# Two-layer mixer and expert kernel: one modulation section summed in 128 equal columns, another moved behind the heads, and norms and splits made chunk by chunk

**Profiler page.** How to read it: one execution, slowest core, us unless ns; L and a number is a source line. 1 busy time by engine, 2 the same in 40 slices (tenths; PEclk the granted TensorE clock), 3 DMA queues, 4 the chain that set the end, 5 groups by cost and what they waited for, 6 DMA issues and landing times.

```text
span 2075.0 us, 37673 instructions
## 1 busy us (share of the span) xinstructions
PE 2010.1 (97%) x14115; PEld 1865.1 (90%) x14115; DVE 1514.4 (73%) x2587; ACT 1005.5 (48%) x1317; POOL 20.6 (1%) x23
## 2 busy tenths in 40 slices
PE   7989899999999999999999999999999999999997
PEld 7987799999999888888899999999999998888886
DVE  4776569896887666666679766688878866666665
ACT  2541344445555444444446554444555554444443
POOL 0030000000000000000000000000000000000000
PEclk6999999999999999999999999999999999999999
DMA  6735557776556677777644545677765567777773
GB/s 241 287 116 193 199 175 239 233 230 219 190 184 209 224 241 243 238 242 239 232 162 149 187 162 179 200 237 232 233 205 178 188 216 238 241 240 242 241 245 133
DMA packets 134443, 440.03 MB, mean 212 GB/s; under 512 B 14912, under 2 KB 15168, under 8 KB 130496
## 3 DMA queue, kind: packets, MB, share of 16 engines
q1 hardware_dynamic: 116480, 406.06, 59.7%
q10 hardware_dynamic: 17856, 32.51, 4.2%
HBM read 402.86 MB, written 35.65 MB: 211 GB/s over the span
## 4 chain that ended last, share of the span: by engine, by line
PE 92%; DVE 4%; ACT 1%; DMA 1%; issue 1%; SPq 0%; DVEq 0%; ACTq 0%
PE ps L539 28%; PE ps L540 27%; PE ps L541 27%; PE ps L770 3%; PE ps L692 1%; PE ps L575 1%; DVE ring_lo L367 1%; PE ps L525 1%; PE ps L746 1%; PE ps L686 1%; ACT ring_hi L361 1%; PE ps L532 0%; DVE arena L1201 0%; DMA ring<-in_down 0%; PE ps L708 0%
## 5 line engine op out<-in xcount | busy, mean ns | idle before, releaser
L367 DVE TENSOR_TENSOR ring_lo<-ring,ring_hi 128x1024 fp32r<-128x1024 f32 x632 | 774.5, 1227 | 304.4 <-ACT ring_hi L361 301.8
L361 ACT ACTIVATE ring_hi<-ring 128x1024 fp32r<-128x1024 f32 x632 | 668.6, 1058 | 645.5 <-PE ps L541 564.3
L539 PE MATMUL ps<-h_hi,ring_lo 128*128 128x256 f32 x2816 | 805.3, 286 | 29.1 <-DVE h_lo L1212 14.7
L541 PE MATMUL ps<-h_hi,ring_hi 128*128 128x256 f32 x2816 | 792.9, 282 | 0.0
L540 PE MATMUL ps<-h_lo,ring_hi 128*128 128x256 f32 x2816 | 792.8, 282 | 0.0
L539 PEld LDWEIGHTS ps<-h_hi,ring_lo 128*128 128x128 f32 x2816 | 534.6, 190 | 33.0 <-issue 24.1
L540 PEld LDWEIGHTS ps<-h_lo,ring_hi 128*128 128x128 f32 x2816 | 535.1, 190 | 0.4 <-issue 0.2
L541 PEld LDWEIGHTS ps<-h_hi,ring_hi 128*128 128x128 f32 x2816 | 534.1, 190 | 0.0
L540 PE MATMUL ps<-ring_lo,w_hi 128*128 128x512 f32 x1024 | 398.3, 389 | 0.0
L541 PE MATMUL ps<-ring_hi,w_hi 128*128 128x512 f32 x1024 | 398.3, 389 | 0.0
L539 PE MATMUL ps<-ring_hi,w_lo 128*128 128x512 f32 x1024 | 398.3, 389 | 0.0
(11 more groups left out here) (255 smaller groups left out, 1318.3 us busy)
## 6 DMA issues: line engine op xcount, KB each, us to landing
ring<-in_down SPq DMA_DIRECT2D x256, 512.0 KB, 4.3
ring<-in_up SPq DMA_DIRECT2D x256, 512.0 KB, 3.6
ring<-in_w_in SPq DMA_DIRECT2D x80, 512.0 KB, 3.6
kept_z<-wf ACTq DMA_DIRECT2D x124, 256.0 KB, 3.1
xT<-kept_z SPq DMA_DIRECT2D x124, 256.0 KB, 4.1
arena<-in_w_ada SPq DMA_DIRECT2D x24, 1024.0 KB, 8.2
ring<-in_wq SPq DMA_DIRECT2D x32, 512.0 KB, 3.8
ring<-in_w_out_ssd SPq DMA_DIRECT2D x8, 512.0 KB, 4.2
```

Source lines behind the costliest of these rows:

```text
L361: nc.scalar.activation(ring_hi[:, part_slot(m), :], ring[:, slot(m), :], ACT.Copy).then_inc(S("high"), 1)
L367: ns.tensor_tensor(ring_lo[:, part_slot(n), :], ring[:, slot(n), :], ring_hi[:, part_slot(n), :].bitcast(fp32), ALU.subtract)\
L539: mm(psum, s_lo, m_hi, start=start, stop=False)
L541: return mm(psum, s_hi, m_hi, start=False, stop=stop)
```

**Old kernel.**

| what | value |
|---|---|
| time, median of 3 | 2082.06 us |
| profiled execution: its own time, its span | 2076.78 us, 2075.0 us |
| PE busy | 2010.1 us (97%) |
| DVE, ACT, POOL busy | 1514.4, 1005.5, 20.6 us |
| DMA | 440.03 MB, mean 212 GB/s |
| chain that ended last | PE 92%, DVE 4% |
| granted PE clock, 16 to 18 us, 18 to 20, 20 to 48 | 1.00, 0.57, 0.50 |
| granted PE clock, 52 to 54 us, 54 to 58 | 0.90, 1.00 |
| granted PE clock, 110 to 115 us, 221 to 235, 235 to 240 | 0.54, 0.82, 0.50 |
| PE busy in 105 to 110 us, 178 to 182, 221 to 235 | 2.31, 0.03, 4.46 us |
| DMA share in 8 to 28 us, 28 to 44 | about 1.01, 0.32 |

**Reference program.**

```python
c_act = jax.nn.silu(c)
mod = (c_act @ w_ada[l] + b_ada[l]).reshape(Bsz, N_MOD, D_MODEL)
shift_m, scale_m, gate_m, shift_f, scale_f, gate_f = [mod[:, i] for i in range(N_MOD)]

h = modulate(rmsnorm(x, norm_mix[l]), shift_m, scale_m)      # h * (1 + scale) + shift
proj = h @ w_in[l]
y_pool = pool_mixer(...)       # trailing means over 2, 4, 8, 16 tokens, minus the token
y_ssd = ssd_mixer(...)         # convolution, 16 heads in two chunks of 128 tokens, rmsnorm
y = jnp.concatenate([y_pool, y_ssd], axis=-1) @ w_out[l]
x = x + gate_m[:, None, :] * y

h = modulate(rmsnorm(x, norm_ffn[l]), shift_f, scale_f)
q = (hf @ w_query).reshape(T, PEER_HEADS, 2, D_KEY // 2)     # opens the expert layer
```

**Change tried.**

- Section 1: each of the 64 products moves one column of `cact` 128 times over, into 128 equal columns of banks 5 and 6. The evacuation reads every 128th column.
- The modulated input is made chunk by chunk: ScalarE writes the high part straight from the normalized input, VectorE the full value and the low part, and TensorE waits for each chunk. The input norm writes to `sq` instead of `hT`.
- Section 2 leaves the `w_in` stage. Its chunks are summed behind the heads, four ahead of the norm of their output and four behind it; its partition sum stands after the first SSD block of `w_out`. The partition sum of section 3 moves behind the last block. The loads move with them.
- `w_out` takes three pool blocks ahead of the first SSD block instead of two, and six banks instead of four.
- The query norm squares in pieces of 4, 2, 1 and 1 chunks, and is applied, shifted and split chunk by chunk; one weight block's low part is made ahead of it instead of three.
- GpSimd makes the pooled means in ten operations over all groups at once instead of one group after the other.

```diff
-        ADA_AT = {0: (0, 4096), 2: (0, 4096), 3: (24640, 12288), 4: (0, 8192), 5: (20544, 12288)}
+        ADA_AT = {0: (0, 4096), 2: (24640, 12288), 3: (0, 8192), 4: (20544, 24640), 5: (8192, 12288)}
...
-        W_OUT = [("pool", 0), ("pool", 1), *[("ssd", m) for m in range(4)], ("pool", 2), ("ssd", 4), ("ssd", 5),
-                 ("pool", 3), ("ssd", 6), ("ssd", 7)]
+        W_OUT = [("pool", 0), ("pool", 1), ("pool", 2), *[("ssd", m) for m in range(6)], ("pool", 3),
+                 ("ssd", 6), ("ssd", 7)]
+        W_OUT_BANK = (0, 1, 2, 3, 4, 5, 0, 1)
...
# SyncE
-                    if i in (1, 3, 5, 7):
-                        if i == 1:
-                            sp.wait_ge(S("ada_acc"), 1)
-                        ada_load(2, i // 2)
                     if i in (9, 11):
                         sp.wait_ge(S("ada_ps"), 1)
-                        ada_load(3, 2 + (i - 9) // 2)
+                        sp.wait_ge(S("ada_acc"), 1)
+                        ada_load(2, 2 + (i - 9) // 2)
...
-                        ada_load(3, 0)
-                        ada_load(3, 1)
+                        ada_load(2, 0)
+                        ada_load(2, 1)
                     b = n - first["w_out"]
-                    if label == "w_out" and 3 <= b < 7:
+                    if label == "w_out" and 3 <= b < 5:
                         if b == 3:
                             sp.wait_ge(S("y_gated"), KC)
                             sp.wait_ge(S("pool_out"), 1)
-                        ada_load(4, b - 3)
-                    if label == "w_out" and 8 <= b:
+                        ada_load(3, 2 * b - 6)
+                        ada_load(3, 2 * b - 5)
+                    if label == "w_out" and 5 <= b < 9:
+                        if b == 5:
+                            sp.wait_ge(S("ada_acc"), 2)
+                        ada_load(4, b - 5)
+                    if label == "w_out" and b in (10, 11):
                         if b == 10:
                             sp.wait_ge(S("ada_acc"), 3)
                         ada_load(5, b - 8)
+                    if n in (first["wq0"] + 1, first["wq0"] + 3):
+                        ada_load(5, (n - first["wq0"]) // 2)
...
# TensorE
                 for c in range(KC):
-                    last = mm(PS[7][:, KC + j:KC + j + 1], ada_direct[:, j, c * P:(c + 1) * P], cact[:, c:c + 1],
-                              start=(c == 0), stop=(c == KC - 1))
+                    last = mm(PS[5 + j // 4][:, j % 4 * P:(j % 4 + 1) * P], ada_direct[:, j, c * P:(c + 1) * P],
+                              cact[:, c:c + 1].to_broadcast([P, P]), start=(c == 0), stop=(c == KC - 1))
...
-                split_linear(w_in_block(i), PS[i % 3][:, 0:T], tag="mix" if i == 0 else None)
+                split_linear(w_in_block(i), PS[i % 3][:, 0:T], chunk_sem="part_split" if i == 0 else None)
...
             pe.wait_ge(S("tok_ready"), 1)
-            ada(2)
...
-            pe.wait_ge(S("mod_ready"), 3)
...
-                if (kind, i) == ("ssd", 5):
-                    ada(3)
+                if (kind, i) == ("ssd", 0):
+                    ada(2)
+            ada(3)
             ada(4)
...
-                    norm_sum("ffn0")
+                    for c in range(KC):
+                        pe.wait_ge(S("ffn0_sq"), c + 1)
+                        last = mm(PS[6][:, 0:T], ones, sq[:, c, :], start=(c == 0), stop=(c == KC - 1))
+                    last.then_inc(S("sumsq"), 1)
...
# ScalarE
-            split_h("mix", hT[:, :, :])
+            act.wait_ge(S("mod_ready"), 2)
+            act.wait_ge(S("x_scaled"), 1)
+            for c in range(KC):
+                A_(h_hi[:, c, :], sq[:, c, :], ACT.Identity, scale=mod[:, KC + c:KC + c + 1], bias=mod[:, c:c + 1])\
+                    .then_inc(S("part_high"), 1)
...
-                    norm_act("ffn0", xT[:, :, :], x_sem, (HC, KC), first_blocks=first["wq0"])
-                    split_h("ffn0", hT[:, :, :])
+                    for a, b in ((0, 4), (4, 6), (6, 7), (7, 8)):
+                        act.wait_ge(S(x_sem), b)
+                        A_(sq[:, a:b, :], xT[:, a:b, :], ACT.Square).then_inc(S("ffn0_sq"), b - a)
+                    make_high(act, first["wq0"])
+                    make_high(act, first["wq0"] + 1)
+                    act.wait_ge(S("sumsq"), NORMS.index("ffn0") + 1)
+                    A_(rstd, PS[6][:, 0:T], ACT.Sqrt, bias=epsc[:, 0:1], scale=1.0 / D).then_inc(S("rms"), 1)
+                    make_high(act, first["wq0"] + 2)
+                    act.wait_ge(S("mod_ready"), 5)
+                    for c in range(KC):
+                        act.wait_ge(S("ffn0_made"), c + 1)
+                        A_(h_hi[:, c, :], hT[:, c, :], ACT.Identity, bias=mod[:, 3 * KC + c:3 * KC + c + 1])\
+                            .then_inc(S("part_high"), 1)
...
# VectorE
-            for f in range(2):
-                for c in range(f * HC, (f + 1) * HC):
-                    last = TS(hT[:, c, :], hT[:, c, :], mod[:, KC + c:KC + c + 1], mod[:, c:c + 1],
-                              ALU.mult, ALU.add)
-                link(last, "norm_done")
-            split_low("mix", hT[:, :, :])
+            for c in range(KC):
+                link(TS(hT[:, c, :], sq[:, c, :], mod[:, KC + c:KC + c + 1], mod[:, c:c + 1], ALU.mult, ALU.add))
+                dve.wait_ge(S("part_high"), c + 1)
+                TTn(h_lo[:, c, :], hT[:, c, :], h_hi[:, c, :].bitcast(fp32), ALU.subtract).then_inc(S("part_split"), 1)
...
-            ada_chunk(2, 0)
...
-                if i < 23:
-                    ada_chunk(2, i - 17)
...
-            for c in range(6, KC):
-                ada_chunk(2, c)
...
-            ada_out(2)
...
             dve.wait_ge(S("y_gated"), KC)
+            for c in range(HC):
+                ada_chunk(2, c)
 
             norm_dve("ssd", mixT[:, NPOOL:, :], mixT[:, NPOOL:, :], lambda c: col("ssd_norm", c))
+            for c in range(HC, KC):
+                ada_chunk(2, c)
+            ada_out(2)
...
+            def ffn0_low(c):
+                dve.wait_ge(S("part_high"), KC + c + 1)
+                STT(h_lo[:, c, :], hT[:, c, :], mod[:, 3 * KC + c:3 * KC + c + 1], h_hi[:, c, :].bitcast(fp32),
+                    ALU.add, ALU.subtract).then_inc(S("part_split"), 1)
...
-                    for j in range(RING):
-                        make_low(dve, v, wq + j)
-                    norm_dve("ffn0", xT[:, :, :], hT[:, :, :], scale, shift)
-                    split_low("ffn0", hT[:, :, :])
+                    make_low(dve, v, wq)
+                    dve.wait_ge(S("rms"), NORMS.index("ffn0") + 1)
+                    link(v.reciprocal(rstd, rstd))
+                    for c in range(KC):
+                        STT(hT[:, c, :], xT[:, c, :], scale(c), rstd, ALU.mult, ALU.mult).then_inc(S("ffn0_made"), 1)
+                        if c >= 2:
+                            ffn0_low(c - 2)
+                    make_low(dve, v, wq + 1)
+                    ffn0_low(KC - 2)
+                    ffn0_low(KC - 1)
+                    make_low(dve, v, wq + 2)
...
# GpSimd
+            for k in range(NPOOL):
+                src, dst = u_pad if k == 0 else p_sum[1 - k % 2], p_sum[k % 2]
+                link(g_.tensor_tensor(dst[:, k:, UPAD:], src[:, k:, UPAD:],
+                                      src[:, k:, UPAD - 2 ** k:UPAD - 2 ** k + T], ALU.add))
+                link(g_.tensor_tensor(p_mix[:, k, :], dst[:, k, UPAD:], inv[:, k, :], ALU.mult))
+            g_.tensor_tensor(p_mix[:, :, :], p_mix[:, :, :], u_pad[:, :, UPAD:], ALU.subtract)\
+                .then_inc(S("pmix_ready"), 1)
```

More of the change, by code:

```diff
@@ L75, in decoder_kernel @@
         NORMS = ["mix", "ssd", "ffn0", "fin"]
-        NORMED = ["mix", "ssd", "ffn0", "mix2", "ffn1", "fin"]
-        SPLITS = ["mix", "ffn0", "mix2", "ffn1"]
+        HALVED = ["mix", "ssd", "fin"]
+        NORMED = ["ssd", "mix2", "ffn1", "fin"]
+        SPLITS = ["mix2", "ffn1"]
         HC = KC // 2
@@ L172, in decoder_kernel @@
         cexp = region(9296, 2, P)
-        p_sum = region(9552, 2, UPAD + T)
-        p_mix = region(10096, NPOOL, T)
-        p_t = region(11120, NPOOL, T)
+        p_sum = (region(10576, NPOOL, UPAD + T), region(6656, NPOOL, UPAD + T))
+        p_mix = region(9552, NPOOL, T)
         qT = region(0, LISTS, T)
@@ L489, in _ @@
                         if l == 0:
-                            normed(sp, "ffn0")
+                            sp.wait_ge(S("w_out_evac"), KC)
                         else:
@@ L523, in norm_sum @@
                     if c % HC == 0:
-                        pe.wait_ge(S("sq_ready"), 2 * NORMS.index(tag) + c // HC + 1)
+                        pe.wait_ge(S("sq_ready"), 2 * HALVED.index(tag) + c // HC + 1)
                     last = mm(PS[bank][:, 0:T], ones, sq[:, c, :], start=(c == 0), stop=(c == KC - 1))
@@ L678, in _ @@
                     for m in (2 * i, 2 * i + 1):
-                        if m >= 4:
-                            pe.wait_ge(S("w_out_evac"), m - 3)
```

(28 more changed lines are left out.)

**Effect.** About level: a run takes 0.25% less time than it did.

The changed kernel takes 2075.03 us (median of 20 runs, 2070.96 to 2079.82) against 2080.23 us for the kernel before in 20 runs (2073.95 to 2085.84). The ratio is 0.9975, with a 95% interval of 0.9965 to 0.9984: 5.2 us faster, where 16 were forecast.

What follows compares the result with a forecast made beforehand. TensorE, busy 97% of the span, was taken to bound the kernel, so early savings should reach the end undiminished. The terms 10 + 3.5 + 0 + 2.5 = 16 us off 2082 gave 2066 us, range 2058 to 2077.

Steps and rivals of the forecast that it cites:

- Opening, 10 us: From the start through section 1 and the first projection block: that block ends near 43 instead of 53 us, 10 us gained.
- the wider products hold the clock high: Section 1's 64 products: at full clock 128 instructions take 14.9 us; with last weights about 28.5 us, they end near 32.5.
- the earlier end of the first block: First projection block: VectorE paces its eight chunks at 0.85 us each, so it ends near 43 instead of 53 us.
- Middle, 3.5 us: After the opening: section 2's chunks leave VectorE, its 1.68 us sum leaves PE, the token wait shortens; 3.5 us gained.
- a chunk of section 2 taken off VectorE's chain: Middle: VectorE loses one section 2 chunk on the chain, 0.76 us, and five behind it.
- a shorter wait for the tokens: Middle: a shorter wait for the tokens, counted within the 3.5 us gained without a figure of its own.
- Output projection, 0: In `w_out`: the third pool block fills a 4.22 us wait, section 2 costs time again; nothing gained up to the norm's sum.
- a wait of 3.5 us and a sum of 1.7: After the first SSD block: section 2's last four chunks hold PE about 3.5 us, and its sum costs 1.7.
- Query norm, 2.5 us: Before the query norm's first product: the 9.86 us wait becomes about 4 us by chunk; 2.5 us gained.
- what was reserved for the pace and the clock: Query norm: VectorE paces the block and the clock may stay low after it, so only 2.5 us was counted.
- the two things that were to make it slower: Clock at half through the wide products (1.4 us lost), and sections 3 and 4 landing some 10 us late: 2090 us.
- the chances (0.86 for faster): Whole kernel: faster 0.86, same 0.11, slower 0.03.

**Why the forecast was right in direction and wrong in size.**

The forecast was 16 us off, 2066 us, as a sum of 10 (opening), 3.5 (middle), 0 (output projection) and 2.5 (query norm). The change gained 5.2 us: 2075.03 us against 2080.23. The main cause is that the change gave back, in stages that the forecast had as gains or as neutral, what it won in the first. The wider pooling operations slow VectorE's decay chain by 2.0 us, a term that the forecast didn't have. In the output projection TensorE now waits 3.2 us for section 2's last chunks, as forecast, and then runs at half clock for 6 us or more, which it didn't price. The opening brought 7 of its 10 us. With GpSimd's pooled means made group by group again, section 2's sum one block later and section 3's between the blocks, the kernel took 2066.76 us against 2074.92 us for the changed kernel on the same chip. Where stages are compared below, two profiles of the changed kernel stand against the only one of before.

- **The source of the gain was named rightly.** Section 1 in 128 equal columns was to hold TensorE's clock. With one column put back and all the rest of the change kept, section 1 takes 24.7 us again, the granted clock is 0.50 from 20 to 48 us, and the `w_dt` product (the product for the decays, behind the first blocks of `w_in`) starts at 83.6 us, against 77.2 with the change and 84.3 before it. The width is worth 6 us. The hand-over of the input by chunks isn't shown to be worth anything: 0.7 us, where the kernels that keep the width differ by 2.2 us in this place.
- **Opening, 10 us: 6.5 to 7.1 came.** The first projection product started 10.1 us earlier, at 38.4 us; the forecast had 36. Its step "the wider products hold the clock high" failed at the end: the last weights landed at 29.7 us instead of 28.5, TensorE waited 3.17 us for them, the clock fell to 0.5, and the last 32 instructions took 5.46 us instead of 3.84. The step behind it failed as well: the forecast took the earlier end of the first block for the gain. VectorE fed that block a chunk every 0.79 us (0.85 was forecast), TensorE's clock fell to 0.5 during it, and the second block started 8.2 us earlier than before (44.97 us), held by its low part, and ran at half clock until some 47 us.
- **Middle, 3.5 us: a loss of 0.6 to 0.9.** The GpSimd rewrite was not priced at all. It does the same sums in operations of up to 1024 elements instead of 256, and VectorE's small products wait for the operation beside them to end: a 16x256 product took 1.20 us, against 0.65 beside the narrow ones and 0.41 before. With the pooling by groups the stage gained 1.3 us. The forecast also counted 0.76 us for a chunk of section 2 taken off VectorE's chain; this brought 0.3 us (the chain started 17.3 instead of 17.6 us after the `w_dt` product), for VectorE then waited 0.32 us for ScalarE's logarithm. And a shorter wait for the tokens, some 1 us of the term, rested on no figure.
- **Output projection, 0: a loss of 3.4 us in one trace, 6.8 in the other.** The forecast's own terms, a wait of 3.5 us and a sum of 1.7 against the 4.22 us filled by the third pool block, add up to a loss of 1.0 and not to nothing. The new wait came as forecast (3.2 us), and the third pool block filled the old one but for 0.8 us. The clock was the omission: behind the 3.2 us of waiting it fell to 0.5 with the 16 one-column instructions, so that the sum took 2.6 to 3.0 us instead of 1.7 and the next five blocks 20 instead of 17.3. This is 3.7 us, where the wait of 4.22 us in the kernel before had cost 1.9. With the sum one block later, the clock stayed at 1.00 and the stage up to the last SSD block took 50.6 instead of 54.5 us. A further fall in one trace, from 218 us, cost 3.3 us and was absent from the other trace of the same kernel and from the kernel in which only the pooling was changed back.
- **Query norm, 2.5 us: 4.0.** The wait before its first product fell from 9.86 to 4.15 us, as forecast; what was reserved for the pace and the clock wasn't needed in full. This term came out better than its sum, and hid 1.5 us of the shortfall.
- **Keys, not forecast: a loss of 1.6 us.** The 64 key instructions took 9.05 us in each of the seven profiles of changed kernels and 7.43 us in the one of before, at a clock of 0.83 in the mean of 10 us against 1.00. Seven of seven speaks for the change, but only one trace of before exists, and the cause stays open.

These terms add up to a gain of 4.9 us by the second profile and 1.8 by the first. Neither of the two things that were to make it slower happened in full: the clock fell only for the last of the wide products, and no engine waited for the weights of sections 3 and 4. The time lies in the range of 2058 to 2077 us, but at its slow end and for reasons that the forecast didn't hold. That the chances (0.86 for faster) were right in direction doesn't mend the sum: four terms were added as if each saved microsecond of waiting left the clock alone.

**What to carry to other kernels.**

When a change shortens waits in front of TensorE, price the clock of each new order as well: a wait of 3.2 us ahead of a one-column sum cost another 3.7 us by the clock, while section 1's products in 128 equal columns ended 5 us earlier than in one column (35.2 against 40.3 us), although they waited 4 us for weights. Put a sum that waits for a slower engine behind the block that fills the wait. And count a rewrite of an idle engine as a change to the engine beside it: fewer, wider GpSimd operations cut GpSimd's busy time from 20.6 to 12.0 us and lengthened the VectorE chain that TensorE was waiting for by 2.0 us.

**What the runs showed of the hardware.**

- TensorE was busy all the time in section 1 with one column moving, and its granted clock still fell to 0.5 between 18 and 19 us, some 3 us after the first of them, and stayed there to its end at 40 us. With 128 columns moving, it was 1.00 from 16 to 30 us although PE was busy only 2.5 us between 24 and 28 us, and fell behind a wait of 3.17 us.
- A VectorE product of two inputs that starts while GpSimd works ends 0.26 to 0.28 us after the GpSimd operation does. Beside GpSimd's 1024- and 768-element additions VectorE's 16x256 products so took 1.20 and 1.57 us, beside 256-element ones 0.65 and 0.72: 10.25 against 8.28 us for the same chain. GpSimd waits as well: its 256-element additions took 0.7 us each with VectorE idle and 1.6 us beside VectorE's operations of 1024 elements. The Trainium skill says in GPSIMD Engine Reference, 1. Specifications, that GpSimd's interfaces to the on-chip memory are shared with VectorE, in contention with VectorE instructions that have two inputs there; the traces agree, 1.20 us for a product that took 0.65 beside a narrower operation.
- One kernel in two profiles took 10.4 and 7.0 us for the same 48 instructions, by the clock alone (0.50 against 1.00 from 218 to 224 us). With an effect of a few microseconds, a stage of one trace can't be compared with the same stage of another before their granted clocks are.
